# The value half of w_up in float32r matmuls of high and low parts, for 20 of 22 pairs

### What is the reference?

```python
def rmsnorm(x, g):
    xf = x.astype(jnp.float32)
    y = xf * lax.rsqrt(jnp.mean(xf * xf, axis=-1, keepdims=True) + EPS)
    return (y * g.astype(jnp.float32)).astype(x.dtype)

def conformer_conv_module(h, w_in, b_in, dw, dw_b, ln_g, ln_b, w_out, b_out):
    u = h @ w_in + b_in
    a, g = jnp.split(u, 2, axis=-1)
    u = a * jax.nn.sigmoid(g)
    u = causal_dwconv(u, dw, dw_b)              # 31 taps
    u = jax.nn.silu(layernorm(u, ln_g, ln_b))
    return u @ w_out + b_out

def conv_ffn(h, w_up, dw, dw_b, w_down):
    u = causal_dwconv(h @ w_up, dw, dw_b)       # 3 taps
    g, v = jnp.split(u, 2, axis=-1)
    return (jax.nn.silu(g) * v) @ w_down

# x (1, 1024, 1024), w_up (1024, 2 * 2816), w_down (2816, 1024), all float32, one layer
x = x + conformer_conv_module(rmsnorm(x, norm_mix[0]), ...)
x = x + conv_ffn(rmsnorm(x, norm_ffn[0]), ff_w_up[0], ff_dw[0], ff_dw_b[0], ff_w_down[0])
```

### Which lines change?

In pairs 2 to 21 the value half of w_up is split: ScalarE copies the tile to float32r (the high part), VectorE subtracts that from the float32 tile and writes the low part as float32r. h is split once in the same way. TensorE then does, for each of the 8 channel tiles, high x high, high x low and low x high instead of one float32 matmul. The splits of a pair are made three pairs ahead, those of pairs 2 to 4 before the output projection's results are read. The gate half and the first two pairs stay as they were. To have room in SBUF, the new tiles lie where buffers of the first stage lay.

```diff
--- before.py
+++ after.py
@@ -76,6 +76,7 @@
 
     STATS = (0, 1, 2, 3, 4, 5, 6, 7)
     BIG, SMALL = 8, 8
+    FIRST_SPLIT, AHEAD = 2, 3
     CH = 1
     LAG = 2
     WD = LAG + 1
@@ -105,16 +106,12 @@
         xg = sb("xg", [P, KT, W])
         first_tile = sb("first_tile", [P, 2, W])
         hT = sb("hT", [P, KT, W])
-        uT = sb("uT", [P, KT, W])
         vT = sb("vT", [P, KT, TC])
         zT = sb("zT", [P, KT, TC])
         x2T = sb("x2T", [P, KT, TC])
         std = sb("std", [P, W])
         rstd = sb("rstd", [P, W])
         sig = sb("sig", [P, 2, W])
-        prods = sb("prods", [P, RING, TC])
-        pool_acc = sb("pool_acc", [P, 2, TC])
-        pool_sum = sb("pool_sum", [P, 2, TC])
         pe_part = sb("pe_part", [P, TC])
         neg_shift = sb("neg_shift", [P, TC])
         off_sq = sb("off_sq", [P, TC])
@@ -124,7 +121,20 @@
         ident = sb("ident", [P, P])
         eps = sb("eps", [P, 1])
         unread = sb("unread", [P, 1])
-        diag = sb("diag", [P, PE_TAPS, P])
+        first = ExitStack()
+
+        def sb_first(name, shape, dt=F32):
+            return first.enter_context(nc.sbuf_tensor(name, shape, dt))
+
+        with first:
+            uT = sb_first("uT", [P, KT, W])
+            prods = sb_first("prods", [P, RING, TC])
+            pool_acc = sb_first("pool_acc", [P, 2, TC])
+            pool_sum = sb_first("pool_sum", [P, 2, TC])
+            diag = sb_first("diag", [P, PE_TAPS, P])
+        up_hi = sb("up_hi", [P, AHEAD, KT, P], F32R)
+        up_lo = sb("up_lo", [P, AHEAD, KT, P], F32R)
+        h2_split = sb("h2_split", [P, KT, 2, TC], F32R)
         big = sb("big", [P, BIG, 2, KT, P])
         small = sb("small", [P, SMALL, D])
         wd_hi = sb("wd_hi", [P, WD, D], F32R)
@@ -172,6 +182,8 @@
             sem("out_done"), sem("x2_ready"), sem("x2_squared"), sem("x2_folded"), sem("rms2_summed"),
             sem("std2_ready"), sem("rstd2_raw"), sem("rstd2_ready"), sem("h2_ready"))
         x2g_ready, first_up_ready = sem("x2g_ready"), sem("first_up_ready")
+        up_hi_ready, up_lo_ready, h2_hi_ready, h2_lo_ready = (
+            sem("up_hi_ready"), sem("up_lo_ready"), sem("h2_hi_ready"), sem("h2_lo_ready"))
         up_g, up_v, g_first, v_first, g_second, v_second, g_taps, v_taps = (
             sem("up_g"), sem("up_v"), sem("g_first"), sem("v_first"), sem("g_second"), sem("v_second"),
             sem("g_taps"), sem("v_taps"))
@@ -371,7 +383,15 @@
                 s.activation(zT[:, k, :], vT[:, k, :], ACT.Silu, scale=col("ln_g", k),
                              bias=col("ln_b", k)).then_inc(z_ready, 1)
 
+            def split_up(p):
+                a.wait_ge(big_loaded[p % BIG], 16 * (p // BIG + 2))
+                if p >= FIRST_SPLIT + AHEAD:
+                    a.wait_ge(up_v, p - AHEAD + 1)
+                s.activation(up_hi[:, p % AHEAD], big[:, p % BIG, 1], ACT.Copy).then_inc(up_hi_ready, 1)
+
             load_table(ACT.Sqrt)
+            for p in range(FIRST_SPLIT, FIRST_SPLIT + AHEAD):
+                split_up(p)
             for m in range(KT):
                 a.wait_ge(x2_ready, m + 1)
                 s.activation(sq[:, m, 0:TC], x2T[:, m, :], ACT.Square).then_inc(x2_squared, 1)
@@ -385,6 +405,10 @@
                 if p >= WD:
                     a.wait_ge(down_done, p - WD + 1)
                 s.activation(wd_hi[:, p % WD, :], small[:, p % SMALL, :], ACT.Copy).then_inc(wd_hi_ready, 1)
+
+            for k in range(KT):
+                a.wait_ge(h2_ready, k + 1)
+                s.activation(h2_split[:, k, 0, :], hT[:, k, 0:TC], ACT.Copy).then_inc(h2_hi_ready, 1)
 
             for p in range(NP):
                 split_down(p)
@@ -398,6 +422,8 @@
                         a.wait_ge(act_ready, p - 1)
                     s.activation(y[:, p % 2, :], up_tile(p, half)[:, FFK - 1:], ACT.Identity,
                                  scale=col("ff_dw", (FFK - 1) * 2 * NP + f), bias=col("ff_dw_b", f)).then_inc(first, 1)
+                if FIRST_SPLIT <= p < NP - AHEAD:
+                    split_up(p + AHEAD)
                 a.wait_ge(g_taps, p + 1)
                 s.activation(silu_g[:, p % 2, :], y_g[:, p % 2, :], ACT.Silu).then_inc(silu_ready, 1)
                 a.wait_ge(act_ready, p + 1)
@@ -531,6 +557,14 @@
                 dve.wait_ge(centred, n + 1)
                 v.tensor_tensor(v_n, v_n, over_tiles(rstd[:, 0:TC]), ALU.mult).then_inc(scaled, 1)
 
+            def split_up(p):
+                n = p - FIRST_SPLIT + 1
+                dve.wait_ge(up_hi_ready, n)
+                v.tensor_tensor(up_lo[:, p % AHEAD], big[:, p % BIG, 1], up_hi[:, p % AHEAD].bitcast(F32),
+                                ALU.subtract).then_inc(up_lo_ready, 1)
+
+            for p in range(FIRST_SPLIT, FIRST_SPLIT + AHEAD):
+                split_up(p)
             for m in range(KT):
                 dve.wait_ge(out_done, m + 1)
                 v.scalar_tensor_tensor(out=x2T[:, m, :], in0=ps[:, B_OUT[m], 0:TC], scalar=col("b_out", m),
@@ -557,6 +591,10 @@
             for half, done in ((0, up_g), (1, up_v)):
                 dve.wait_ge(done, 1)
                 v.tensor_tensor(up_tile(0, half), ps[:, half, 0:TC], rstd[:, 0:TC], ALU.mult).then_inc(first_up_ready, 1)
+            for k in range(KT):
+                dve.wait_ge(h2_hi_ready, k + 1)
+                v.tensor_tensor(h2_split[:, k, 1, :], hT[:, k, 0:TC], h2_split[:, k, 0, :].bitcast(F32),
+                                ALU.subtract).then_inc(h2_lo_ready, 1)
 
             for p in range(NP):
                 for half, y, first, second, taps in ((0, y_g, g_first, g_second, g_taps),
@@ -696,6 +736,19 @@
                 for half, signal, free in ((0, up_g, g_taps), (1, up_v, v_taps)):
                     if p >= UP_BANKS // 2:
                         pe.wait_ge(free, p - UP_BANKS // 2 + 1)
+                    if half and p >= FIRST_SPLIT:
+                        pe.wait_ge(up_lo_ready, p - FIRST_SPLIT + 1)
+                        tile = ps[:, (2 * p + half) % UP_BANKS, 0:TC]
+                        for k in range(KT):
+                            if p == FIRST_SPLIT:
+                                pe.wait_ge(h2_lo_ready, k + 1)
+                            h2_hi, h2_lo = h2_split[:, k, 0, :], h2_split[:, k, 1, :]
+                            w_hi, w_lo = up_hi[:, p % AHEAD, k, :], up_lo[:, p % AHEAD, k, :]
+                            mm(tile, w_hi, h2_hi, start=(k == 0), stop=False)
+                            mm(tile, w_hi, h2_lo, start=False, stop=False)
+                            ins = mm(tile, w_lo, h2_hi, start=False, stop=(k == KT - 1))
+                        ins.then_inc(signal, 1)
+                        continue
                     for k in range(KT):
                         h2 = hT[:, k, 0:TC]
                         if p == 0:
```

### What did one profiled run look like?

One profiled execution on the slowest core, in us unless ns is written; L12 is line 12 of the kernel. 1 busy time (PEld: TensorE's weight loads), 2 busy tenths in 40 slices (PEclk: granted clock), 3 DMA queues, 4 the chain that ended last, 5 costly groups with the idle time before them and its releaser, 6 DMA issues.

```text
span 215.0 us, 3844 instructions; the slowest of 8 cores (212.9 to 215.0 us)
## 1 busy us (share of the span) xinstructions
PE 204.3 (95%) x1348; PEld 195.7 (91%) x1348; DVE 116.3 (54%) x346; ACT 109.3 (51%) x273; POOL 94.0 (44%) x118
## 2 busy tenths in 40 slices
PE   7499999999789999999999999999999999999994
PEld 6389999998779999999999999999999999999982
DVE  0569999999975435814453444444443265333331
ACT  2435988897979333416452433344444356434421
POOL 1901998998810003004452444444444355533340
PEclk9999999999979888888888888888888888888888
DMA  5999999999997300299997788778787993000002
GB/s 125 274 342 348 341 321 357 338 335 340 334 343 273 117 2 0 85 340 299 316 298 242 253 276 284 270 274 297 277 294 225 281 335 153 3 0 0 0 0 98
DMA packets 9810, 48.85 MB, mean 227 GB/s; under 512 B 1216, under 2 KB 1344, under 8 KB 6080
## 3 DMA queue, kind: packets, MB, share of 16 engines
q1 hardware_dynamic: 9504, 48.31, 67.4%
q10 hardware_dynamic: 288, 0.31, 0.5%
HBM read 48.09 MB, written 0.52 MB: 226 GB/s over the span
## 4 chain that ended last, share of the span: by engine, by line
PE 71%; DVE 19%; ACT 4%; DMA 3%; issue 1%; SPq 0%; DVEq 0%; ACTq 0%
PE ps L706 44%; PE ps L718 16%; DVE ps L498 10%; PE ps L660 8%; DMA xT<-in_x 3%; ACT prods L334 2%; PE ps L592 2%; DVE sq L419 1%; DVE uT L448 1%; DVE hT L431 1%; DVE vT L498 1%; DVE ps L495 1%; PE ps L602 1%; DVE ps L489 1%; DVE vT L471 1%
## 5 line engine op out<-in xcount | busy, mean ns | idle before, releaser
L706 PEld LDWEIGHTS ps<-hT,big 128*128 128x128 f32 x672 | 93.0, 221 | 1.6
L283 POOL TENSOR_TENSOR wd_lo<-small,wd_hi 128x1024 fp32r<-128x1024 f32 x22 | 52.0, 2363 | 94.7 <-ACT wd_hi L387 94.7
L706 PE MATMUL ps<-hT,big 128*128 128x130 f32 x672 | 93.1, 307 | 0.0
L387 ACT ACTIVATE wd_hi<-small 128x1024 fp32r<-128x1024 f32 x22 | 23.1, 1052 | 25.1 <-DMA small<-in_w_down 25.1
L567 DVE SCALAR_TENSOR_TENSOR y_g<-ps,cols,y_g 128x128 f32<-128x128 f32 x21 | 7.4, 351 | 51.5 <-ACT y_g L399 51.5
L334 ACT ACTIVATE prods<-uT,cols 128x130 f32<-128x130 f32 x94 | 29.5, 390 | 5.2 <-DVE uT L448 5.2
L618 PE MATMUL ps<-hT,big 128*128 128x160 f32 x224 | 31.0, 300 | 0.0
L618 PEld LDWEIGHTS ps<-hT,big 128*128 128x128 f32 x224 | 30.5, 190 | 0.2 <-issue 0.2
L498 DVE SCALAR_TENSOR_TENSOR ps<-uT,cols,ps 128x130 f32<-128x130 f32 x110 | 30.3, 348 | 0.0
L266 POOL TENSOR_TENSOR pool_acc<-pool_acc,prods 128x130 f32<-128x130 f32 x62 | 24.9, 436 | 0.3 <-ACT prods L334 0.2
L718 PE MATMUL ps<-wd_hi,act_hi 128*128 128x512 f32 x44 | 21.1, 478 | 0.0
(11 more groups left out here) (92 smaller groups left out, 201.7 us busy)
## 6 DMA issues: line engine op xcount, KB each, us to landing
big<-in_w_up SPq DMA_DIRECT2D x22, 1024.0 KB, 7.5
small<-in_w_down SPq DMA_DIRECT2D x22, 512.0 KB, 8.5
big<-in_w_in SPq DMA_DIRECT2D x7, 1024.0 KB, 17.7
small<-in_w_out SPq DMA_DIRECT2D x8, 512.0 KB, 27.0
xT<-in_x SPq DMA_DIRECT2D x2, 320.0 KB, 5.5
big<-in_w_in SPq DMA_DIRECT2D x2, 256.0 KB, 7.2
big<-in_w_in SPq DMA_DIRECT2D x1, 512.0 KB, 9.4
out<-out_sb SPq DMA_DIRECT2D x1, 256.0 KB, 2.1
```

The lines of the kernel that those rows point to most:

```text
L283: g.tensor_tensor(wd_lo[:, p % WD, :], small[:, p % SMALL, :], wd_hi[:, p % WD, :].bitcast(F32), ALU.subtract).then_inc(wd_lo_ready, 1)
L387: s.activation(wd_hi[:, p % WD, :], small[:, p % SMALL, :], ACT.Copy).then_inc(wd_hi_ready, 1)
L706: ins = mm(ps[:, (2 * p + half) % UP_BANKS, 0:TC], big[:, p % BIG, half, k, :], h2, start=(k == 0), stop=(k == KT - 1))
```

### What were the times without the change?

| what | us |
|---|---|
| time, median of 3 runs | 216.44 (215.85 to 217.32) |
| span of the profiled execution (slowest core) | 215.0 |
| the same, all 8 cores | 212.9 to 215.0 |
| TensorE matmul busy | 204.3 (95%) |
| TensorE weight load busy | 195.7 (91%) |
| VectorE, ScalarE, GpSimd busy | 116.3, 109.3, 94.0 |
| granted TensorE clock, each 10 or 15 us stretch from 110 us to the end | 0.81 |
| span of the pair stage | about 83 to 213 |

### What was expected?

TensorE was taken to bound the kernel from 83 us on, with weight loads pacing the value halves: 216.4 us before plus 20 us gives 236, shaded to 235 us for a somewhat better clock; range 211 to 246 us.

### Faster or slower?

Slower: a run takes 8.0% more time than it did.

The changed kernel takes 236.19 us (median of four, 234.06 to 238.81) where the kernel before takes 216.14 us (215.51 to 217.32) beside it: slower, with a ratio of 1.080, 95% interval 1.073 to 1.086. The ratio is taken over fast runs alone, and two of the four, 238.16 and 238.81 us, were slow ones, in which cores 0 and 1 ended 2.5 us or more after all others; the other two took 234.06 and 234.21 us, 17 to 18 us more than before. The profiled execution (234.06 us) has a span of 231.9 us on its slowest core, and 229.9 to 231.9 us on all eight.

What follows compares the result with a forecast made beforehand.

Steps and rivals of the forecast that it cites:

- the load's pace: TensorE's value half: weight loads set the pace at about 0.135 us, 24 records take 3.24 us, 20 us more in all.
- two readings of the kernel before: Weight loads: 190 ns at full clock, 221 at 0.81; four transposes' loads spaced 0.11 us at a clock near 0.9.
- the spacing before: Value half before: float32 matmul records spaced 93.1 us / 672 = 0.139 us, so 16 of them take 2.22 us.
- the clock: Pairs: granted clock taken as 0.81; the sum of 236 us was shaded to 235 us for a somewhat better clock.
- The rival of a full clock: Pairs: array streams less, full clock granted, 5.8 us per pair instead of 6.0, end 212 us; faster by over 1%: 0.23.
- A second rival: TensorE's value half: a weight load of 0.07 us, ending at 205 us; all outcomes faster by over 1% had 0.23.
- a third: TensorE's value half: a narrow float32r matmul needs float32's four passes, ending near 305 us; no chance of its own given.
- the work around it: Three splits before the output projection's residuals and eight of h cost under 1 us; neither ScalarE nor VectorE becomes the limit.

### Why was the prediction right, and where its steps were off?

**The main cause is the number of weight loads.** The change turns 16 matmul records of a value half into 24, 160 more per core, and each of them brings its own load of 128 weight columns. Loads follow each other every 0.133 us at a granted clock of 0.81 and every 0.112 us at full clock, and no faster, however little the matmul has to stream: with the moving operand cut from 130 to 66 columns they stayed 0.11 us apart at full clock, and with the weights cut from 128 to 64 columns they came 0.067 us apart at 0.81. Putting float32 back in the value half, with the splits kept and three subtractions placed later, took 217.81 us beside 238.74 us of the change and 217.72 us of the kernel before on the same chip. That is 20.9 us for the records, and 160 x 0.133 = 21.3 us is what they add at 0.81. On cores of that chip at full clock, where 160 x 0.112 = 17.9 us is the sum, the change ended 17.6 us after the kernel before (medians of the spans, 213.0 and 195.4 us).

**One float32 matmul is two records, each of two passes.** That a record streams its columns twice shows where it has more of them. The w_in matmuls of the kernel before move 160 columns against the same 128 weight columns, and at 0.81 (its core 3) 64 of them take

```profile
42.50 10.68 PE L618 MATMUL ps<-hT,big 128*128 128x160 f32 x64
```

which, less the last one's length of about 0.33 us, is 0.164 us each. That is longer than a load, and twice what one pass over 160 columns takes if 130 take 0.067 us. So the change saves streaming: three passes of 130 columns (0.20 us at 0.81) for the 0.27 us of a float32 matmul. But a float32 matmul needs two loads, which its two records just cover (0.133 us of streaming beside a load of that length), and the three float32r matmuls need three. The saved streaming turned into time in which the array waits for weights. The prediction had this mechanism: the load sets the pace at about 0.135 us, and a half goes to 3.24 us. Measured: 0.133 us and 3.2 us.

**How the load's pace was found, with some luck.** The prediction had two readings of the kernel before. The first was that the mean load grew from 190 to 221 ns when the clock fell from full to 0.81, so some 130 ns of it scale with the clock. Taken at its word, that is 130 ns at full clock and 160 ns at 0.81, where the runs show 112 and 133 ns between loads; the length of a load record is not the spacing. The second was that the loads of four transposes came 0.11 us apart at a clock near 0.9. The clock there was 0.81 (81 to 82 us), and a single one of these loads is 0.16 us long and not 0.22, so the row says (0.55 - 0.16) / 3 = 0.13 us at 0.81, which is the right number. The 0.135 us lay between one reading that was too long and one that was too short. That the load sets the pace was argued; the runs with narrow operands show it.

The Trainium skill, page "TensorE: Matmul & The Clock Gate", section "LDWEIGHTS (loading the stationary operand)", puts a load at columns / 1.2 in ns, 107 ns for 128 columns, and says that only the columns count. The trace agrees: 112 ns between loads at full clock, and half the spacing with half the columns. The Trainium skill, same page, section "Back-to-back issue gap", has about 81 ns per matmul for a stream of loads and matmuls at 128 moving columns. The float32r records here are 112 ns apart at full clock, so for them the measurement decides. The Trainium skill, same page, section "Weight-path perf modes — Fast Weight Load (FWL) and DoubleRow", says that the faster load is for types other than FP32. Here float32r loads take as long as float32 ones (212 and 210 ns), which agrees if float32r counts as FP32.

**Off by a little: the spacing before.** The prediction divided the busy time of the float32 records by their count and had 0.139 us. That time also holds the pipelined tail at the end of each run of matmuls; a burst of 32 records covers 4.45 us, and less the last one's 0.31 us that is 31 spacings of 0.1336 us. So the half before was 2.14 us and not 2.22 us, and the step from before to after is 1.07 us per pair at 0.81 and not 1.0.

**Off in the other direction: the clock.** The prediction took 0.81 for all pairs, added 20 us and took off 1 us for a somewhat better clock. Two of the four runs took 234.1 us, 17 to 18 us more than before, and the other two 238.2 and 238.8 us, about 22 us more. The 235 us lay between two outcomes that the prediction did not tell apart, so that it came within 1 us of either the lower two or the median of all four is partly luck. In the traced execution the clock was 0.81 until about 184 us and full from then on. A pair takes 5.85 us before and 6.91 us after at 0.81, and 4.93 and 5.84 us at full clock. Some 12.5 of the 20 changed pairs fell in the first part and 7.5 in the second: 12.5 x 1.06 + 7.5 x 0.91 = 20.1 us. But the kernel before, on its six cores with the same clock, had 16.8 pairs behind it at 184 us and the changed one 14.5 (the pairs began at 85.5 and 85.9 us), so about 2.3 more pairs of the changed kernel ran at full clock, which gives back 2.3 x 0.92 = 2.1 us. The estimate is 18 us; the six cores of before ended at 212.9 to 214.3 us, all eight of the changed kernel at 229.9 to 231.9, 18.2 us apart by their medians. Where nearly all pairs ran at 0.81, on the other chip, the same change cost 21.0 us (238.74 - 217.72).

**The rival of a full clock.** Its story was that the array streams less per us, the clock is granted in full, and the kernel ends at 212 us, faster than before. The price was right: on the chip where some cores had full clock nearly throughout, the changed kernel ended on them at 211.5 to 214.2 us. The condition did not come with the change: in the traced executions on the chip of the result the clock was at 0.81 until at least 182 us on every core, in both kernels, and on the other chip each of the four runs of the change had cores with a mean clock of 0.85 to 0.87, which set the time of 238.7 us. Nor is a full clock a gain of the change where the kernel before has it too: such cores ended at 194.2 to 196.8 us before. With the moving operand cut to 66 columns every core did have full clock from 100 to 190 us, in one run, and that run was 9 us slower than the kernel before beside it (218.58 and 209.27 us), whose cores had mean clocks of 0.87 to 0.93. A second rival, loads every 0.07 us and 205 us in all, falls by the 0.11 us spacing, and a third, four passes for a narrow float32r matmul and 305 us, falls by the 0.067 us spacing at 130 columns.

**A missed step: the work around it.** The prediction gave under 1 us for the three splits ahead of the residual additions and the splits of h, and saw no limit in VectorE. On cores at full clock the early subtractions held TensorE for 1.0 to 1.3 us. With float32 records in the value half and the subtractions moved behind the first residual additions, such cores ended 2.0 us after those of the kernel before (medians 197.4 and 195.4 us), and the low part of the product came late five times, for 2.7 us together. With float32 put back and the subtractions in their place, the kernel stayed 3.9 us above before (213.12 beside 209.27 us). Of these 3.9 us the trace shows the 1.1 us wait, and the lower mean clock of that kernel, 0.884 beside 0.899, would account for about 3.4 us by estimate; the split between the two is open, since the kernel before wasn't traced on that chip. On cores at 0.81 the same subtractions fit under TensorE's work and cost nothing that was measured. So this step was mis-sized for cores at full clock and did not show in the result.

### What carries over to other kernels?

Count weight loads before counting passes. For matmuls of 128 weight columns the load is the price of a record while one pass over the moving columns is shorter than it, which by estimate is below some 260 columns (0.133 us of load, 0.067 us for 130 columns, both at 0.81). So replacing one float32 matmul (two loads) by three float32r ones (three loads) lost at 130 columns. At 512 moving columns a record streams for 0.26 us and hides its load; that the same trade wins there was not run. Where two products share their weights, put their moving operands side by side: joined to 260 columns, with the sum of the two halves left out, a value half again needed 16 loads, and the kernel took 208.80 us beside 209.27 of before and 213.12 with float32, though at a higher mean clock than either (0.932, 0.899 and 0.884). Read the spacing of records from the timeline, not from busy time over count nor from the length of one, and compare spacings, and times too, at the same granted clock.

### What did the runs show of the hardware beyond that?

One program on one chip, in one execution, had cores with full clock in the pairs that ended at 212 to 214 us and cores at 0.81 that ended at 236 us; the time is that of the second. The cores did this in neighbouring pairs: 0 and 1, and 4 and 5, at full clock, 2 and 3, and 6 and 7, at 0.81. Chips differed too: the kernel before took 216.1, 209.3 and 217.7 us on the three. A forecast for a change that adds TensorE records is therefore only as sharp as the clock that it assumes: the same 160 records are 17.9 us at full clock and 21.3 us at 0.81.
